# A gated delta-rule layer: one half of a weight remainder is computed between two convolution halves, and a small transpose is issued a quarter later

## The edit

Three steps change their place in the list. `lo:4:0` goes from the first quarter of `k1:0` to the place between `conv:k0:0` and `conv:k0:1`, behind `hi:4:0`, which itself now stands ahead of `conv:k0:1`; `lo:4:1` goes from the second quarter of `k1:0` to the first. `ba:t` goes from behind the last quarter of `k1:0` to behind the first quarter of `k1:1`, and `ba:0` to behind the second.

```diff
     unit:ba:0:0
-    unit:ba:0:1 conv:k0:0 conv:k0:1 hi:4:0
+    unit:ba:0:1 conv:k0:0 hi:4:0 lo:4:0 conv:k0:1
     unit:ba:0:2 evac:ba:0 hi:4:1
     unit:ba:0:3 hi:5:0 silu:k0:0:0
-    unit:k1:0:0 lo:4:0 hi:5:1
-    unit:k1:0:1 lo:4:1 silu:k0:1:0 silu:k0:0:1
+    unit:k1:0:0 lo:4:1 hi:5:1
+    unit:k1:0:1 silu:k0:1:0 silu:k0:0:1
     unit:k1:0:2
-    unit:k1:0:3 ba:t lo:5:0 l2:k0:0 lo:5:1 hi:6:0 evac:k1:0 silu:k0:1:1 ba:0
-    unit:k1:1:0
-    unit:k1:1:1
+    unit:k1:0:3 lo:5:0 l2:k0:0 lo:5:1 hi:6:0 evac:k1:0 silu:k0:1:1
+    unit:k1:1:0 ba:t
+    unit:k1:1:1 ba:0
     unit:k1:1:2
     unit:k1:1:3 lo:6:0 hi:6:1 evac:k1:1 norm:k0:0
```

## The program it belongs to

```python
def gated_deltanet_mixer(x, w_in, conv_w, a_log, dt_bias, norm_w, w_out):
    proj = x @ w_in
    qkv, z, b, a = jnp.split(proj, [...], axis=-1)
    qkv = jax.nn.silu(causal_depthwise_conv(qkv, conv_w))     # 4 taps
    q, k, v = jnp.split(qkv.astype(jnp.float32), [GDN_KEY_DIM, 2 * GDN_KEY_DIM], axis=-1)
    q = jnp.repeat(l2norm(q.reshape(...)), rep, axis=2)
    k = jnp.repeat(l2norm(k.reshape(...)), rep, axis=2)
    beta = jax.nn.sigmoid(b.astype(jnp.float32))
    g = -jnp.exp(a_log) * jax.nn.softplus(a.astype(jnp.float32) + dt_bias)
    o = chunk_gated_delta_rule(q, k, v, g, beta)
    ...
    return o.reshape(bsz, t, GDN_VAL_DIM).astype(x.dtype) @ w_out
```

## The kernel as it stood

| | |
|---|---|
| time, median of 3 runs | 1391.81 us (1390.88 to 1392.62) |
| profiled execution: its time, span | 1392.02 us, 1390.1 us |
| TensorE matmuls busy | 1376.6 us, 99% of the span |
| VectorE busy | 1019.3 us, 73% |
| ScalarE busy | 1041.5 us, 75% |
| granted TensorE clock | 0.999 |

### One profiled run, no edit

How to read it: one execution, slowest core, us unless ns; L and a number is a source line. 1 busy time by engine, 2 the same in 40 slices (tenths; PEclk the granted TensorE clock), 3 DMA queues, 4 the chain that set the end, 5 groups by cost and what they waited for, 6 DMA issues and landing times. The chain is left out here.

```text
span 1390.1 us, 20772 instructions
## 1 busy us (share of the span) xinstructions
PE 1376.6 (99%) x7865; PEld 1135.2 (82%) x7865; DVE 1019.3 (73%) x1422; ACT 1041.5 (75%) x1959; POOL 75.0 (5%) x174
## 2 busy tenths in 40 slices
PE   8999999999999999999999999999999999999998
PEld 7788887888888888888888888887788888888886
DVE  6888788877666767676667766677988877876665
ACT  7667566758777755788787878778888886687875
POOL 8000000000000020000000000001210300000000
PEclk9999999999999999999999999999999999999999
DMA  8543553345556475656555655645553433565652
GB/s 261 171 138 106 172 180 125 119 151 195 199 182 206 172 263 191 197 182 199 195 191 185 204 193 193 200 155 172 157 161 100 125 109 109 181 205 189 198 196 91
DMA packets 168964, 240.37 MB, mean 173 GB/s; under 512 B 21714, under 2 KB 114800, under 8 KB 168864
## 3 DMA queue, kind: packets, MB, share of 16 engines
q1 hardware_dynamic: 166496, 233.57, 51.6%
q0 software_dynamic: 2336, 5.46, 1.3%
q10 hardware_dynamic: 32, 0.01, 0.0%
HBM read 236.12 MB, written 2.88 MB: 172 GB/s over the span
## 5 line engine op out<-in xcount | busy, mean ns | idle before, releaser
L245 DVE TENSOR_TENSOR w_lo<-raw,w_hi 128x2048 fp32r<-128x2048 f32 (+2 forms) x297 | 507.0, 1720 | 111.5 <-ACT w_hi L227 110.8
L227 ACT ACTIVATE w_hi<-raw 128x2048 fp32r<-128x2048 f32 (+2 forms) x297 | 427.7, 1460 | 112.9 <-DMA raw<-in_ffn_w_gate_up 84.0
L263 PE MATMUL A<-w_hi,x_hi 128*128 128x512 f32 (+1 forms) x600 | 241.9, 403 | 2.3 <-DVE w_lo L245 1.9
L265 PE MATMUL A<-w_hi,x_lo 128*128 128x512 f32 (+1 forms) x600 | 231.5, 386 | 0.0
L264 PE MATMUL A<-w_lo,x_hi 128*128 128x512 f32 (+1 forms) x600 | 231.1, 385 | 0.0
L751 ACT ACTIVATE ffn_ffn_hT<-ffn_ffn_hb 32x128 f32<-32x128 f32 x640 | 196.5, 307 | 18.0 <-DVE ffn_ffn_hb L816 3.5
L263 PE MATMUL Q<-w_hi,x_hi 128*128 128x512 f32 x520 | 202.7, 390 | 0.0
L265 PE MATMUL Q<-w_hi,x_lo 128*128 128x512 f32 x520 | 202.3, 389 | 0.0
L264 PE MATMUL Q<-w_lo,x_hi 128*128 128x512 f32 x520 | 202.3, 389 | 0.0
L263 PEld LDWEIGHTS A<-w_hi,x_hi 128*128 128x128 f32 x600 | 112.8, 188 | 27.2 <-DVE w_lo L245 3.1
L265 PEld LDWEIGHTS A<-w_hi,x_lo 128*128 128x128 f32 x600 | 112.7, 188 | 23.5
(11 more groups left out here) (504 smaller groups left out, 2123.1 us busy)
## 6 DMA issues: line engine op xcount, KB each, us to landing
raw<-in_ffn_w_gate_up SPq DMA_DIRECT2D x176, 512.0 KB, 4.6
raw<-in_ffn_w_down SPq DMA_DIRECT2D x88, 512.0 KB, 4.1
raw<-in_w_in SPq DMA_DIRECT2D x48, 512.0 KB, 4.4
raw<-in_gdn_w_in SPq DMA_DIRECT2D x48, 512.0 KB, 4.6
raw<-in_sc_w_in SPq DMA_DIRECT2D x24, 512.0 KB, 4.4
raw<-in_w_out SPq DMA_DIRECT2D x16, 512.0 KB, 4.6
raw<-in_gdn_w_out SPq DMA_DIRECT2D x16, 512.0 KB, 4.1
raw<-in_w_mem_kv SPq DMA_DIRECT2D x8, 512.0 KB, 6.3
```

The lines of the kernel that those rows point to most:

```text
L227: ins = act.activation(net.w_hi[:, v % RING, part], net.raw[:, v % RING, part], ACT.Copy)
L245: ins = dve.tensor_tensor(net.w_lo[:, v % RING, part], net.raw[:, v % RING, part], net.w_hi[:, v % RING, part].bitcast(F32), ALU.subtract)
L263: pe.matmul(out, xh, hi[:, k, c, :], start=start and k == 0, stop=False)
L265: mm = pe.matmul(out, xl, hi[:, k, c, :], start=False, stop=stop and k == nk - 1)
```

## Expected

The prediction took TensorE, busy 99% of the span, as the bound, with one 1.34 us wait for VectorE's remainder weights. It added 0.25 + 0.31 = 0.56 us to 1391.8 and forecast 1392.3 us, range 1391.2 to 1393.6.

## Timing with the edit

The edit hardly moved the run time (+0.18%).

The changed kernel takes 1394.54 us (median of 16 runs, 1393.51 to 1396.09) beside 1392.05 us (16 runs, 1390.83 to 1393.45) of the kernel before: a ratio of 1.0018, 95% interval 1.0011 to 1.0026, some 2.5 us slower. The profiled execution took 1394.28 us with a span of 1392.4 us.

What follows compares the result with a forecast made beforehand.

Steps and rivals of the forecast that it cites:

- Both halves of the convolution still precede the last remainder half: VectorE's work before the second half's remainder weights, ended at 956.35: the change takes none of it away.
- TensorE works without a break but for one wait: Where the change acts: TensorE stands only 1.34 us, after key chunk 1's first half, for the second half's remainder weights.
- 0.25 us of waiting for the rounded weights: First remainder half on VectorE: ScalarE ends the rounded weights at 951.30, VectorE comes at 951.08; adds about 0.25 us.
- its way to a slower end: ScalarE rounds 0.72 us earlier, its load perhaps not landed; VectorE idles, TensorE pays some 3 us, 1394.8 us; slower: 0.05.
- The turn of the narrow rows: On TensorE: 0.31 us, inside its wait before the change, stands on the path once moved behind the next quarter.
- A gain over 0.2% is hardly possible: Whole kernel: TensorE's whole wait is only 1.34 us, so faster by over 0.2% got chance 0.02.
- the sum of 0.56 us: Time added at TensorE's wait: 0.25 us for the rounded weights plus 0.31 us for the turn, 0.04% of 1391.8.

## Review

### Why the prediction was wrong

The main cause: with the remainder half ahead of the second convolution half, the clamp that stands behind that convolution on VectorE (the step that lets ScalarE begin the silu of key chunk 0) starts 2.05 us later (all delays here are counted from one step ahead of the change, the first tap of the convolution on ScalarE), and ScalarE's silu, which waits for the clamp, with it. From that silu to the norm of key chunk 0 ScalarE works without a gap (10.69 us before the change), and TensorE already waited 0.50 us for that norm before it could transpose key chunk 1. So a delay at the head of ScalarE's row of work comes out whole at TensorE: with the later copy of the narrow rows (0.50 us more) the transposes start 2.54 us later, and the kernel is 2.49 us slower.

Two variants show it. With TensorE kept busy by nine spare matmuls in its wait, so that its own path was 1.58 us shorter, the kernel took 1394.68 us, no less than the 1394.54 us of the change; TensorE then waited 1.59 us for the norm. With the spare matmuls and the clamp put ahead of the remainder half as well, it took 1393.29 us.

Point by point:

- **Both halves of the convolution still precede the last remainder half, so no work is taken away in front of that end.** Right, and it is where the reading stopped. The step that failed is that TensorE works without a break but for one wait, so that only the end of the last remainder half counts. TensorE had a second wait in the stretch, 0.50 us for ScalarE's norm, and VectorE's row ends in two things that others wait for: the last remainder half, in front of which the work is the same in either order, and the clamp, in front of which it is a remainder half more. The clamp lies ahead of ScalarE's path to the norm, and that path was already the later one by 0.50 us before the change. Nothing in the sum stood for it. Of the 2.54 us, the remainder half itself is 1.14, the wait for its rounded weights 0.25, the wait for their load some 0.67, and the narrow rows 0.50.
- **0.25 us of waiting for the rounded weights.** With ScalarE's order put back, so that the load was not waited for, the weights were ready 0.27 us later: the term was right for that case. But in the change ScalarE comes to the rounding ahead of a tap and waits 0.54 us for its load, VectorE idles 0.83 us, and the weights are ready 0.92 us later. The prediction named this as its way to a slower end, with 1394.8 us, and held it unlikely. That its figure lies near the measured 1394.54 is luck: with the load out of the way the kernel still took 1393.92 us beside 1392.21 us, and 1.84 of the 2.54 us of delay were still there.
- **The turn of the narrow rows (their transpose on TensorE), 0.31 us, comes onto the path.** It does come onto TensorE's path, where it costs 0.49 us (the unit around it took 6.05 us instead of 5.56 with that part of the change alone), but the time is set by ScalarE's. With the turn's place alone changed the kernel took 1392.60 beside 1392.07 us, a difference inside its interval, and the transposes started 0.45 us later, since ScalarE copies the narrow rows behind another copy and waits 0.34 us for VectorE in between.
- **A gain over 0.2% is hardly possible.** Right. The forecast of 1392.3 us fell 2.2 us short of 1394.54, because the sum of 0.56 us was a sum over one of two paths.

What was not foreseen at all is the low clock: in the profiled execution TensorE ran for some 3.5 us at half its granted clock after a wait of 2.49 us and lost 1.47 us. It looks like the cause, since 0.92 us of later weights, 0.49 of the turn and 1.47 add up to 2.88 us, from which TensorE's old wait of 0.50 us came off: 2.38, near the measured 2.54. The spare matmuls show that it is not what sets the time: without the low clock TensorE arrived earlier and waited longer. Two paths of nearly equal length met there, and with the clock full only shortening ScalarE's changed the time. The low clock is not harmless in general: with the clamp early and no spare matmuls, the three of 11 runs with a lower mean clock (0.997 or 0.998) took 1394.66 us and more, the other eight 1393.14 us in the median. That the clamp's delay carries the loss in the change itself rests on these runs and on the traces. With the clamp early the transposes still started 0.61 to 0.74 us later than before, which the later copy of the narrow rows (0.45 us by itself) explains but for 0.2 to 0.3 us, and the medians (1393.29 and 1393.51 us) lie 1.08 and 1.30 us above the kernel before; what makes up the rest stays open.

### What to carry to other kernels

When work of one engine changes places, list every result that stands behind it on that engine, and ask of each who waits for it next; the order of two steps that keeps the end of the second unchanged still delays everything that was between them. A short wait of the busy engine (here 0.50 us for a norm) marks a path with no slack at all, even if a longer wait stands just ahead of it (here 1.34 us for the weights). And before a low clock or a long wait is taken for the price, fill it: if the time only moves into the next wait, another engine sets it, and the price may come back once that engine is made faster.

### What the runs showed of the hardware

In the profiled execution of the change, the granted clock of TensorE was at its upper level (1.00, 2.4 GHz) in the wait and for the first 1.3 us of work after it, and only then fell to 0.50 (1.2 GHz), with matmuls every 0.43 us instead of 0.23, until it was full again some 3.5 us later. It did so after 2.49 us without work; in the profiled executions of other variants it stayed at 1.00 after waits of 1.89, 1.84 and 1.52 us, and with nine spare matmuls in a wait as long. The profile holds one execution of each. The mean clocks of the timed runs say that the fall does not come every time, and not only in the change: they are at 0.997 or 0.998 in ten of 16 executions of the change, in three of the 11 of the variant that waited 1.89 us, in five of the 11 of the one that waited 1.84 us and in five of the 11 of the one whose wait was cut into 0.69 and 1.16 us, and never under 0.999 where TensorE waited 1.52 us or had its wait filled. The Trainium skill, "TensorE: Matmul & The Clock Gate", Part 1, says that the throttled state is the default and that activity releases it; the rows agree as far as they go, at 0.50 behind the wait and 1.00 with the wait filled. In the change that halved clock cost no time, as it only took the place of a wait.
